# Chunk attention alone on TensorE: output-projection tiles moved behind it, key tiles packed into full steps, the sums of heads on two PSUM pairs in turn

### Which function is being tuned?

```
h = x @ w_in                                   # differential q,k,v and chunk q,k,v
ya = diff_attention(4 heads)                   # two softmaxes per head, chunk-causal over all keys
s  = q . k / 8 + bias[clip(q - k, -128, 128)]  # chunk attention: 8 heads of 64, own 64-token chunk
yb = softmax(s) @ v                            #   and the 8 chunks before it
x = LN(alpha * x + concat(ya, yb) @ w_o)
x = LN(alpha * x + cross_attention(x, mem))    # 4 heads, 256 memory tokens
x = LN(alpha * x + relu(x @ w_up)^2 @ w_down)
```

### What was edited?

- `chunk_steps` replaces `chunk_kts`: a step can hold two key tiles side by side in the PSUM pair. For G > 0 a head pair has five steps of 512 queries each (384+128, 512, 512, 256+256, 384+128), for G = 0 three (512, 384+128, 256): 72 steps for 112. `segments` says which columns belong to which key tile; biases and masks go by segment, the exponential goes over the whole step.
- The second fill list is gone. `vp 1` stands at the end of the first list. There are no `wh` units; tokens 0 to 1023 are projected as `("wo", t)`, t = 0 to 7, at the head of `cross_order`, with `ln`, `xn`, `tr` and the affine part of the first 512 tokens behind them.
- The sums of the head pairs go to `p2` and `p3` in turn, and `ct` uses the pair of its own head pair. The last `ct` stands behind the first `wo`.

```
-def chunk_kts(G):
+def chunk_steps(G):
     if G == 0:
-        return [0, 3, 1, 2]
-    return [kt for n in range(4) for kt in (4 * G - 4 + n, 4 * G + n)]
+        return [(0,), (1, 3), (2,)]
+    return [(4 * G - 2, 4 * G - 4), (4 * G,), (4 * G - 1,), (4 * G - 3, 4 * G + 2), (4 * G + 1, 4 * G + 3)]

+def segments(m):
+    out, at = [], 0
+    for kt in ATT[m][3]:
+        j0, j1 = chunk_geom(ATT[m][1], kt)
+        out.append((kt, at, j0, j1))
+        at += j1 - j0
+    return out
...
 fill_order:
-    c = [(("vp", 1, h, mt), 0.44, 0) for h in range(4) for mt in range(2)]
...
-        wo = [(("wh", t, half), 1.75, behind) for t in range(4 * G, 4 * G + 4) for half in range(2)]
...
-    return d, c
+    return d + [(("vp", 1, h, mt), 0.44, 0) for h in range(4) for mt in range(2)]
...
 attention_order, chunk part:
+    for m in range(N_DIFF, len(ATT), 2):
+        first = closes(m)
+        if first:
+            values(m)
         if m + 2 < len(ATT):
             o.extend([("A", m + 2), ("A", m + 3)])
         if not first:
             values(m)
         values(m + 1)
...
 cross_order:
-    o += affine(0, 0) + scores(0, wo[8:9], cast(0, 1) + wo[9:10] + affine(0, 1) + wo[10:12])
+    o += wo[:1] + last_heads + wo[1:5] + cast(0, 0) + wo[5:8] + turn(0, 0) + affine(0, 0)
+    o += scores(0, wo[8:9], cast(0, 1) + wo[9:10] + affine(0, 1) + wo[10:12])
...
 psum_plan:
-                take(group_of(it[1]), "p2")
+                heads = [ATT[m][1:3] for m in range(N_DIFF, len(ATT)) if opens(m)]
+                take(group_of(it[1]), "p2" if it[1] < N_DIFF else f"p{2 + heads.index(ATT[it[1]][1:3]) % 2}")
+        elif k == "ct":
+            take(it, plan["co", it[1], it[2]][0])
...
 TensorE, scores and values of a step:
+                        for kt, at_, j0, j1 in segments(m):
+                            for t in range(2):
+                                rows = slice(t * 64, t * 64 + 64)
+                                j = e.matmul(PS[b + t][:, at_:at_ + j1 - j0], QKT[rows, 12 + hp, kt * 128:(kt + 1) * 128],
+                                             QKT[rows, 8 + hp, 128 * kt + j0:128 * kt + j1], start=True, stop=True)
...
-                                j = e.matmul(PS[4 + t][:, (c0 + n) * 65:(c0 + n + 1) * 65], p[:, t, n * 128:(n + 1) * 128],
+                                    j = e.matmul(PS[b + t][:, (c0 + n) * 65:(c0 + n + 1) * 65],
+                                                 p[:, t, at_ + n * 128:at_ + (n + 1) * 128], VB[:, kt, 2 * hp + t, 0:65],
...
 VectorE, bias:
+                    for _, at_, j0, j1 in biases(m):
...
-                        pp = pspair(b)[:, :, 0:wa]
+                        pp = pspair(b)[:, :, at_:at_ + wa]
                         e.tensor_tensor(pp, pp, BT[:, 2 * hp:2 * hp + 2, j0:j0 + wa], ALU.add).then_inc(s_bias, 1)
```

More of the change, by code:

```diff
@@ L52, in chunk_geom @@
     return max(0, q0 - 128 * kt), min(640, q0 + 512 - 128 * kt)
[L55 removed]
+CHUNK_UNITS = [("c", G, hp, kts) for G in range(NG) for hp in range(4) for kts in chunk_steps(G)]
 ATT = DIFF_UNITS + CHUNK_UNITS
@@ L59, with masks, biases, up_to @@
 ROPE = [(4 * half + c, G) for G in range(NG) for half in range(2) for c in range(4)]
-MASKED = [m for m in range(len(ATT)) if (ATT[m][1] == ATT[m][3] if m < N_DIFF else chunk_geom(ATT[m][1], ATT[m][3])[1] > 576)]
-BIASED = [m for m in range(N_DIFF, len(ATT)) if chunk_geom(ATT[m][1], ATT[m][3])[0] < 256]
+def segments(m):
[5 more added lines that the diff above has]
+    return out
+def masks(m):
+    if m >= N_DIFF:
+        return [x for x in segments(m) if x[3] > 576]
+    return [None] if ATT[m][1] == ATT[m][3] else []
+def biases(m):
+    return [x for x in segments(m) if x[2] < 256] if m >= N_DIFF else []
+def up_to(m, what):
+    return sum(len(what(n)) for n in range(m + 1))
 def group_of(m):
@@ L142, in fill @@
     def fill(m, part):
-        f = fills[0] if m < N_DIFF else fills[1]
-        while f and f[0][2] <= m and owed[0] > part * f[0][1]:
-            unit, us, _ = f.pop(0)
+        while fills and owed[0] > part * fills[0][1]:
+            unit, us, _ = fills.pop(0)
             o.append(unit)
@@ L164, in values @@
         o.extend(later.pop(m, []))
-    for m in range(0, len(ATT), 2):
+    for m in range(0, N_DIFF, 2):
         first = closes(m)
@@ L170, in attention_order @@
         if m + 2 == N_DIFF:
-            o.extend(f[0] for f in fills[0])
-            fills[0].clear()
-            owed[0] = 0.0
+            o.extend(f[0] for f in fills)
+            fills.clear()
+        o.extend([("A", m + 2), ("A", m + 3)])
+        if not first:
+            values(m)
+        values(m + 1)
+    for m in range(N_DIFF, len(ATT), 2):
+        first = closes(m)
+        if first:
+            values(m)
         if m + 2 < len(ATT):
@@ L178, in attention_order, with cross_order @@
         values(m + 1)
[L179 to L184, removed]
+    return o, [u for m in sorted(later) for u in later[m]]
+def cross_order(last_heads):
     o = []
@@ L668, in _ @@
                     e.dma_start(out=MB, in_=mem_d.rearrange("(t p) n -> p t n", p=128)).then_inc(s_mem, 16)
-                elif k == "V" and it[1] in MASKED:
+                elif k == "V" and masks(it[1]):
                     m = it[1]
@@ L768, in _ @@
                     else:
[L769 to L774, removed]
+                        G, hp = g, h
+                        for kt, at_, j0, j1 in segments(m):
[3 more added lines that the diff above has]
+                                             QKT[rows, 8 + hp, 128 * kt + j0:128 * kt + j1], start=True, stop=True)
                     done(j, it)
@@ L1010, in _ @@
                     else:
[L1011 to L1014, removed]
+                        w = sum(j1 - j0 for _, _, j0, j1 in segments(m))
+                        if biases(m):
+                            e.wait_ge(s_bias, up_to(m, biases))
                         empties(e.activation(p[:, :, 0:w], pspair(b)[:, :, 0:w], AF.Exp, scale=0.125), it)
```

75 lines of the change are left out of this document (24 added, 51 removed).

### Where does the old version spend its time?

How to read it: one execution, slowest core, us unless ns; L and a number is a source line. 1 busy time by engine, 2 the same in 40 slices (tenths; PEclk the granted TensorE clock), 3 DMA queues, 4 the chain that set the end, 5 groups by cost and what they waited for, 6 DMA issues and landing times.

```text
span 1223.5 us, 19443 instructions; the slowest of 8 cores (1214.1 to 1223.5 us)
## 1 busy us (share of the span) xinstructions
PE 1078.9 (88%) x6912; PEld 547.3 (45%) x6912; DVE 600.7 (49%) x937; ACT 510.9 (42%) x671; POOL 316.3 (26%) x252
## 2 busy tenths in 40 slices
PE   3999889989887577776899989999999999999994
PEld 1454455555574233333444434444444444444442
DVE  2345226364634744434284656593333333334897
ACT  3453554656565344534546685630131023002442
POOL 3445000000010000000660969492000000000677
PEclk9999998999999667656799999999999999999997
DMA  9904302020476640000300240304314040301123
GB/s 149 197 1 70 70 1 36 1 36 1 62 113 135 131 115 1 1 1 1 104 1 1 32 73 1 49 22 69 43 27 70 1 69 8 62 6 30 69 87 120
DMA packets 40812, 63.14 MB, mean 52 GB/s; under 512 B 2192, under 2 KB 28176, under 8 KB 40720
## 3 DMA queue, kind: packets, MB, share of 16 engines
q0 software_dynamic: 31760, 38.28, 21.3%
q1 hardware_dynamic: 8960, 23.63, 5.7%
HBM read 89.68 MB, written 8.39 MB: 80 GB/s over the span
## 4 chain that ended last, share of the span: by engine, by line
PE 69%; DVE 13%; ACT 8%; issue 7%; DMA 1%; DVEq 1%; POOL 0%; ACTq 0%; POOLq 0%
PE psall L706 57%; PE psall L793 3%; PE psall L918 2%; ACT arena L1015 2%; PE psall L765 2%; ACT arena L1009 2%; PE psall L773 2%; DVE psall L1261 2%; PE psall L712 1%; DMA arena<-x 1%; DVE arena L1301 1%; ACT arena L1040 1%; DVE arena L1170 1%; DVE arena L1387 1%; DVE arena L1171 1%
## 5 line engine op out<-in xcount | busy, mean ns | idle before, releaser
L706 PE MATMUL psall<-arena 128*128 128x512 bf16 (+1 forms) x3584 | 805.6, 384 | 23.5 <-DVE arena L1248 7.6
L706 PEld LDWEIGHTS psall<-arena 128*128 128x128 bf16 x3584 | 350.2, 100 | 442.4 <-issue 73.6
L1073 ACT ACTIVATE arena<-psall 128x1024 f32<-128x1024 f32 x64 | 65.2, 1023 | 300.7 <-PE psall L706 300.1
L1009 ACT ACTIVATE arena<-psall 128x1024 bf16<-128x1024 f32 (+1 forms) x144 | 131.4, 978 | 75.8 <-PE psall L765 75.6
L1362 DVE TENSOR_TENSOR arena<-arena 128x1024 bf16<-128x1024 f32 x64 | 108.1, 1701 | 109.8 <-ACT arena L1073 109.8
L1015 ACT ACTIVATE arena<-psall 128x1024 bf16<-128x1024 f32 (+3 forms) x112 | 75.7, 704 | 90.9 <-DVE psall L1261 60.8
L647 POOL TENSOR_TENSOR arena<-arena 128x1024 f32<-128x1024 f32 x32 | 82.3, 2571 | 64.5 <-ACT arena L1045 64.5
L793 PE MATMUL psall<-arena 128*128 128x129 bf16 x1088 | 81.4, 226 | 15.6 <-DVE arena L1161 11.6
L1387 DVE TENSOR_TENSOR arena<-arena,psall 128x1024 f32<-128x1024 f32 x47 | 57.3, 1219 | 70.8 <-PE psall L706 70.8
L793 PEld LDWEIGHTS psall<-arena 128*128 128x128 bf16 x1088 | 68.7, 101 | 35.2 <-issue 28.6
L649 POOL TENSOR_TENSOR arena<-arena 128x1024 f32<-128x1024 f32 x32 | 79.8, 2493 | 4.9 <-POOL arena L647 0.4
(11 more groups left out here) (119 smaller groups left out, 886.1 us busy)
## 6 DMA issues: line engine op xcount, KB each, us to landing
arena<-x SPq DMA_DIRECT2D x4, 2048.0 KB, 15.6
arena<-w_up POOLq DMA_DIRECT2D x8, 1024.0 KB, 14.4
arena<-w_down POOLq DMA_DIRECT2D x8, 1024.0 KB, 10.9
out<-arena SPq DMA_DIRECT2D x15, 512.0 KB, 2.6
arena<-w_in POOLq DMA_DIRECT2D x6, 1024.0 KB, 11.4
arena<-x POOLq DMA_DIRECT2D x16, 256.0 KB, 19.5
arena<-lnp SPq DMA_DIRECT2D x3, 1024.0 KB, 10.2
arena<-arena SPq DMA_DIRECT2D x32, 64.0 KB, 6.0
```

The costliest lines, as they stand in the source:

```text
L706: i = e.matmul(out, lhs, rhs, start=n == 0, stop=n == len(pairs) - 1)
L1009: empties(e.activation(p[:, :, 0:w], pspair(b)[:, :, 0:w], AF.Exp, scale=0.125), it)
L1073: empties(e.activation(rl[n % 2].rearrange("p (t n) -> p t n", t=2), pspair(b), AF.Relu), it)
```

### How fast was the old version?

| | |
|---|---|
| median of 3 runs | 1225.99 us (1225.69 to 1226.2) |
| the profiled execution's own time | 1225.08 us |
| its span on the slowest core, 7 | 1223.5 us |
| spans of the 8 cores | 1214.1 to 1223.5 us |
| TensorE busy | 1078.9 us |
| VectorE, ScalarE, GpSimd busy | 600.7, 510.9, 316.3 us |
| granted TensorE clock, mean over the span, core 7 | 0.929 of full |

### Did it help?

New time over old: 0.9674, so faster.

The changed kernel takes 1186.37 us in the median (1184.68 to 1186.77), the kernel before beside it 1226.1; the ratio is 0.9674 with a 95% interval of 0.9657 to 0.9691. A repetition beside other kernels gave 0.9672 (0.9651 to 0.9694). The forecast was 1178, its range 1160 to 1200: the direction holds and so does most of the sum; the gain is 39.7 us where 48 were forecast, and the time is the one that rival 1 named.

A forecast was written before the change was run, and what follows sets the result against it. The prediction took the step chain through the slower PSUM pair in chunk attention as the bound. Terms -76 (head pairs), -7 (G = 0), +4 (vp 1) and +31 (behind the stage) gave -48 us, so 1178 us, range 1160 to 1200.

The forecast's parts named there:

- rival 1: Chunk attention: clock stays at 1.2 GHz, TensorE becomes the bound, head pairs cost 7.6 us, 1185 us in all; chance 0.20.
- What bounds: Chunk attention: each step's chain through its PSUM pair binds; slower pair p1 takes 8.6 us per head pair, p0 6.2.
- Fewer, fuller steps: Chunk attention, G > 0: five packed steps give head pairs of 7.0 us, twelve in 84 us for 160.2.
- the prediction's own signs: Chunk attention: span near 111 us, head pairs 6.4 to 7.2 us; wrong if head pairs take 8 us or more.
- 0.4 us beside the chain: Chunk attention: queued division and closing V add 0.4 us per head pair to the chain, 0 to 1 possible.
- The full clock: Chunk attention: a head pair takes 6.4 us at the full clock, 7.2 at the low one.
- The second set of sums: Chunk attention: removes the next head pair's wait for the division, worth a few tenths of a us.
- G = 0: Start of chunk attention: three steps for four per head pair, 27 us (24 to 31) for 33.8, gain 7.
- `vp 1`: Moved into differential attention: adds 4 us there, 0 if it falls into gaps, up to 8.
- Behind chunk attention: After the last V: eight wo 27.8 us, transposes 1.95, TensorE idle 3.2 ahead of S(0,0); sum +31.4 us.
- paid once either way: Behind chunk attention: the clock's climb to full speed costs the same before and after, so it adds nothing.
- The clock: Chunk attention: by the rule of low default and activity lifting it, taking dense matmuls out speaks against the change.

The follow-up runs named there:

- move_only: Against the kernel before: only the fills moved (vp 1 into differential attention, wo 0 to 7 behind chunk attention), steps not packed; 1208.9 us, ratio 0.9786.
- both: The changed kernel with the edits of turn_early and scores_first together; 1170.8 us, ratio 0.9551 against the kernel before.
- turn_early: The changed kernel with the transposes of the first 512 tokens ahead of wo 7 instead of behind it; 1182.1 us, ratio 0.9643 against the kernel before.
- hold3: The changed kernel with all sums in p2, ct in bank 6 and three unread 256-column matmuls per step of G > 0; 1180.3 us, ratio 0.9631.
- scores_first: The changed kernel with the next two steps' scores always ahead of a closing V; no ratio, times 1194.6 to 1341 us, stage 111.3 us for 120.7.

### Why was the prediction right, and where it was off?

- **What bounds.** Right as far as tested: the reading that a chain through the score pairs sets the pace, and that p1 carried it, held when packing was undone: 8.86 us measured in move_only, 8.6 and 8.7 in the text. The 8.7 rests on 56 us for the `wh` tiles, where their rows have 49.8; by these it would be 9.2.
- **Fewer, fuller steps.** Right in kind, mis-sized: 7.0 us per head pair where 7.76 were measured (93.1 / 12), 9.1 us for twelve. Most of it is the sum at the low level. It gave "7.2 us at the low clock"; core 5 of the changed kernel, at a mean clock of 0.50, took 7.68, and 12 x 0.48 are 5.8 us. The step "with the level at full a third of the time, as a mean near 0.66 in rows 2 says" takes another 0.2 off, or 2.4 us for twelve: it carried the mean of a stage that held `wh` tiles over to a stage without them, where it was 0.52. The rest, 0.1 per head pair, is the start and end of the twelve. By the prediction's own signs, the stage took 121.0 us for "near 111", and head pairs lay above its 7.2 but under its limit of 8.
- **"0.4 us beside the chain"** is the term that fell short at the low level: if the chain's 6.5 is right, 1.2 of the 7.68 stand beside it. Putting the closing V's behind the scores takes away 0.5 to 0.6 of them at like clocks (`both`, core 5, against turn_early). How the remaining 0.6 splits is not shown.
- **Rival 1** named the low clock, 7.6 us and 1185, and all three nearly came. Its reason did not: it made TensorE the bound with 6.6 us and its waits, but TensorE was busy for 5.8 of 7.68 us (core 5, 58.2 us for ten head pairs), and a clock of 0.98 to 1.00 in hold3 took only 0.44 us from a head pair. So its time is right in part by luck.
- **The full clock** was priced at 0.8 us per head pair. hold3 got 0.4 with 1.6 us of added matmuls (an estimate from its expectation), the cores of the changed kernel point to 0.5 and those of `both` to 0.8.
- **The second set of sums**, "worth a few tenths": nothing in this order, 1.9 us lost where G = 0, 6.5 us gained in another order.
- **G = 0**: 27.9 for 27, with the loss of 1.9 in it.
- **`vp 1`**: 0.4 for 4. The units fell into gaps: from 240 to 300 us TensorE was busy for 52.4 us before and 56.0 after. Read, not tested by a kernel of its own.
- **Behind chunk attention**: +34.3 for +31.4. The idle stretch was 3.71 for 3.2, the eight `wo` with the climb took 30.2, and the climb was paid a second time behind the idle stretch (52 matmuls in 12.90 us for 11.3 at full speed), which "paid once either way" had excluded.
- **The clock.** The rule that the prediction named (Trainium skill, TensorE: Matmul & The Clock Gate, What's actually happening: the low rate is the default, activity lifts it) spoke against taking dense work out of the stage, and the traces agree in direction: packed steps had a mean clock of 0.73 with fills, 0.52 without, 0.96 with added matmuls. By rows it cost 2.4 of the 9.1 us that the head pairs missed, not all of them; rival 1, which carried it, had been given a chance of 0.20.

What stays open: a head pair's time at the full clock without added matmuls, for which there are only the two estimates from the cores; how packing's gain splits between balance and shorter chains; and the 0.6 us beside the chain that no run took apart.

### What carries over to other kernels?

Where each engine is half idle, sum the chain per buffer, not per engine: the sum of the slower of two alternating buffers, 8.6 us, came near the 8.86 measured, and packing, which balances and shortens the sums, gave 1.4% behind the move and 2.2% alone. Leave room for what stands beside the chain: here it was 1.2 us for an assumed 0.4, and that missed more than the clock did. The clock of a stage is no property of the stage: take dense work out of it and price what is left at the low level, unless a row shows otherwise. Before an experiment adds something to hold the clock, see what else its edit moves, and read the clock's worth from cores of one execution that differ in it. A second buffer pays only in an order that lets it be used; test such edits together, as here a loss of 1.7 and a gain of 1.1 us of the stage became a gain of 7.1.

### What was not expected of the hardware?

Equal busy shares went with different clocks: TensorE was busy for 73% of the head pairs' window before and 76% after, at 0.66 and 0.52. And two cores of scores_first stood at 0.81 through 160 us of dense matmuls and ended 23 us later than their neighbours at 1.00.
